# Two conditioning blocks moved into the output projection, and the order of the work between the gates and the projection

**Trace summary.** The page is one execution under the profiler, slowest core; times in us unless marked ns, Lnnn a source line. Parts: engine busy times, 40 slices in busy tenths (PEclk is TensorE's granted clock), DMA queues, the critical chain, the costliest instruction groups (busy, mean ns, idle before and its releaser), DMA issues.

```text
span 1339.0 us, 19202 instructions
## 1 busy us (share of the span) xinstructions
PE 1253.5 (94%) x8190; PEld 560.8 (42%) x8190; DVE 282.6 (21%) x560; ACT 196.2 (15%) x345; POOL 119.1 (9%) x178
## 2 busy tenths in 40 slices
PE   2899979949999999999999999999999999999976
PEld 1687957733333333333333333333333333333322
DVE  0652874684001000001000000001010010001027
ACT  3514252220000110000000000000001000100022
POOL 3010124010100000000000100000001001000000
PEclk8799988959999999999999999999999999999978
DMA  9654469299999999999999999999999999999974
GB/s 317 199 161 165 152 248 303 89 388 398 352 419 421 421 421 421 409 409 422 407 408 419 420 416 420 421 420 401 416 421 420 421 421 420 422 422 421 421 301 177
DMA packets 95077, 486.43 MB, mean 363 GB/s; under 512 B 13650, under 2 KB 21853, under 8 KB 45303
## 3 DMA queue, kind: packets, MB, share of 16 engines
q1 hardware_dynamic: 83306, 461.15, 85.8%
q0 software_dynamic: 8608, 20.82, 4.2%
q10 hardware_dynamic: 3076, 3.22, 0.7%
HBM read 470.26 MB, written 18.04 MB: 365 GB/s over the span
## 4 chain that ended last, share of the span: by engine, by line
PE 81%; DMA 8%; DVE 5%; SPq 3%; ACTq 1%; ACT 1%; issue 1%; DVEq 0%; POOLq 0%
PE psum L1917 61%; PE psum L1580 4%; PE psum L1575 2%; PE psum L1576 2%; PE psum L1577 2%; DMA raw<-in_moe_w_gate 2%; DMA raw<-in_moe_w_down 2%; SPq L489 2%; PE psum L1907 2%; DMA bd_x<-in_lru_wx 1%; ACTq L766 1%; DMA raw<-in_ada_w 1%; PE psum L2038 1%; PE psum L1737 1%; PE psum L1642 1%
## 5 line engine op out<-in xcount | busy, mean ns | idle before, releaser
L1917 PE MATMUL psum<-raw,xb 128*64 128x512 f32 (+1 forms) x1920 | 304.4, 513 | 0.4 <-DMA raw<-in_moe_w_gate 0.4
L1917 PE MATMUL psum<-raw,aT 128*64 128x512 f32 (+1 forms) x1728 | 301.1, 532 | 3.7 <-DMA raw<-in_moe_w_down 3.5
L1917 PE MATMUL psum<-raw,xa 128*64 128x512 f32 x1280 | 283.5, 595 | 0.0
L1501 DVE TENSOR_SCALAR act_t<-psum 128x512 f32<-128x512 f32 (+1 forms) x46 | 28.4, 642 | 873.4 <-PE psum L1917 873.4
L1917 PEld LDWEIGHTS psum<-raw,xb 128*64 128x64 f32 (+1 forms) x1920 | 100.4, 126 | 189.4 <-issue 175.4
L1917 PEld LDWEIGHTS psum<-raw,aT 128*64 128x64 f32 (+1 forms) x1728 | 98.4, 129 | 187.3 <-issue 167.0
L1917 PEld LDWEIGHTS psum<-raw,xa 128*64 128x64 f32 x1280 | 88.2, 137 | 169.7 <-issue 169.7
L673 POOL DMA_INDIRECT xrow<-h_scratch,gidx x24 | 27.5, 1144 | 464.6 <-PE psum L1580 430.5
L989 ACT ACTIVATE glu<-psum 128x512 f32<-128x512 f32 (+1 forms) x46 | 24.2, 559 | 292.1 <-PE psum L1917 292.1
L1575 PE MATMUL psum<-hT_hi,w_hi 128*128 128x260 f32 x208 | 59.3, 285 | 0.0
L1576 PE MATMUL psum<-hT_lo,w_hi 128*128 128x260 f32 x208 | 58.9, 283 | 0.0
(11 more groups left out here) (398 smaller groups left out, 925.2 us busy)
## 6 DMA issues: line engine op xcount, KB each, us to landing
raw<-in_moe_w_gate SPq DMA_DIRECT2D x128, 1024.0 KB, 26.2
raw<-in_moe_w_up SPq DMA_DIRECT2D x128, 1024.0 KB, 26.7
raw<-in_moe_w_down SPq DMA_DIRECT2D x128, 1024.0 KB, 26.9
raw<-in_ada_w SPq DMA_DIRECT2D x24, 1024.0 KB, 8.3
raw<-in_w_in SPq DMA_DIRECT2D x7, 1024.0 KB, 11.5
x<-in_x_prompt SPq DMA_DIRECT2D x2, 2048.0 KB
raw<-in_w_out SPq DMA_DIRECT2D x4, 1024.0 KB, 13.1
yrow_a<-y_scratch SPq DMA_DIRECT2D x2, 2048.0 KB, 10.9
```

What stands on the lines that cost most here:

```text
L1501: v.tensor_scalar(act_t[:, b, 0:bank.shape[1]], bank, 8.0, -6.0, ALU.min, ALU.max).then_inc(u_done, 1)
L1917: last = mm(out[w * g4:w * g4 + w, :], x, weights[:, 8 * w * g4:8 * w * g4 + 8 * w], start=start, stop=stop)
```

**Starting point.**

| what | value |
|---|---|
| median of 3 runs (lowest to highest) | 1341.56 us (1337.92 to 1342.29) |
| the profiled execution | 1340.82 us, of which span 1339.0 us |
| PE busy | 1253.5 us |
| DVE, ACT, POOL busy | 282.6, 196.2, 119.1 us |
| the projection's first matmul | 208.34 us |
| moved by DMA | 486.43 MB, mean 363 GB/s |

**Reference program.**

```python
mod = (silu(c) @ ada_w + ada_b)
sh1, sc1, g1, sh2, sc2, g2 = split(mod, 6)
h = rms_norm(x, norm1_g) * (1 + sc1) + sh1
z = h @ w_in                       # 1024 -> 1792
u_pool, v_conv, g_conv, x_lru, g_lru = split(z)
o_pool = pool_mixer(u_pool) * pool_scale             # 256 channels
o_conv = silu(layer_norm(depthwise_conv(v_conv * sigmoid(g_conv))))   # 256
o_lru  = rg_lru(x_lru) * gelu(g_lru)                 # 512; two gate products, sqrt, a scan
x = x + g1 * (concat(o_pool, o_conv, o_lru) @ w_out)
h = rms_norm(x, norm2_g) * (1 + sc2) + sh2
x = x + g2 * moe(h)                # router, top 4 of 32 experts, 1024 -> 1024 -> 1024
y = rms_norm(x, final_g)
```

**Modification.** It leaves the mathematics as it is.

- Blocks 10 and 11 (rows 6 and 7, `g2`) leave the list of chunks. `late_block` makes them after `project_out(1)` and `project_out(2)`; their four 1 MB pieces go to two buffers of the expert ring, and SP loads them behind the router's and the experts' biases, the third and fourth after a wait on `late_used`. ScalarE copies rows 6 and 7 behind the first two `h2T` copies; GpSimd stores each behind a spill of `x2`.
- On TensorE block 6 stands between `gates(2)` and `gates(3)`, and `pool_mix` behind block 9.
- On ScalarE the convolution's tanh stands ahead of `gates(2)`; row 3 and the first `hi` of `w_out` ahead of the pooling copies; those copies now also write the high half `oT` and `oS`.
- On VectorE `split_conv` stands between `before_root(2)` and `before_root(3)`, `scale_rows` behind both LRU groups; `split_pool` keeps only its subtraction; VectorE makes the low halves 0, 1 and 3.
- GpSimd makes the low half 2 alone, ahead of its stores of rows 4 and 5.

```diff
 WIN = D_IN // 256
-ADA_B = 16
+ADA_B = 12
+LATE = 4
 WOUT = 4
...
 SLOT = ([0, 1, 2, 3, 4, 5, 6, 7] + [0, 1, 2, 3] + [2, 5, 6, 7] + [4, 0, 1]
-        + [3, 5, 6, 7, 2, 4, 0, 1, 5, 6, 7, 1] + [3, 2, 4, 0])
-LOADS = [("mod", i) for i in range(13)] + [("out", 0), ("mod", 13), ("mod", 14), ("out", 1), ("out", 2), ("mod", 15), ("out", 3)]
+        + [3, 5, 6, 7, 2, 4, 0, 1] + [3, 2, 4, 0])
+LOADS = [("mod", i) for i in range(ADA_B)] + [("out", i) for i in range(WOUT)]
 STACK_SLOTS = (5, 6, 7)
...
                 sp.dma_start(bias_raw[E * r:E * r + E, 1, :], moe_b_up[0, :, h]).then_inc(bias_loaded, 16)
+            for c in range(LATE):
+                if c >= 2:
+                    sp.wait_ge(late_used, c - 1)
+                n = 4 + (ADA_B + c) // 2
+                sp.dma_start(raw2[:, 3 + c % 2, :].rearrange("p (k n) -> p k n", k=4),
+                             ada[:, 4 * (c % 2):4 * (c % 2) + 4, n * 512:(n + 1) * 512]).then_inc(raw_full[5 + c % 2], 16)
...
-            for n in range(8):
-                if n in (4, 5):
-                    g.wait_ge(ada_sc, n - 3)
-                else:
-                    g.wait_ge(ada_ev, 5 + n if n < 4 else 3 + n)
+            def mod_rows(n):
                 for j in range(4):
-                    g.dma_start(mod_d[:, 512 * n + P * j:512 * n + P * j + P], modst[32 * j:32 * j + NC, n % 2, :])                        .then_inc(mod_out[n % 2], 16)
-            for c in C_OUT[2:4]:
-                g.wait_ge(hi_done, split_no(c) + 1)
-                g.tensor_tensor(w_lo[:, SLOT[c], :], raw[:, SLOT[c], :], hi_slot(c).bitcast(F32), ALU.subtract)\
-                    .then_inc(lo_pool, 1)
+                    g.dma_start(mod_d[:, 512 * n + P * j:512 * n + P * j + P], modst[32 * j:32 * j + NC, n % 2, :])\
+                        .then_inc(mod_out[n % 2], 16)
+            for n in range(4):
+                g.wait_ge(ada_ev, 5 + n)
+                mod_rows(n)
+            c = C_OUT[2]
+            g.wait_ge(hi_done, split_no(c) + 1)
+            g.tensor_tensor(w_lo[:, SLOT[c], :], raw[:, SLOT[c], :], hi_slot(c).bitcast(F32), ALU.subtract)\
+                .then_inc(lo_pool, 1)
+            for n in range(4, 6):
+                g.wait_ge(ada_sc, n - 3)
+                mod_rows(n)
             for t in range(TT):
...
                 g.dma_start(x2_d[t * P:t * P + ROWS[t], :], x2[0:ROWS[t], t, :]).then_inc(x2_spill, 16)
+                if t < 2:
+                    g.wait_ge(ada_ev, 9 + t)
+                    mod_rows(6 + t)
             g.wait_ge(x2_spill, 16 * TT)
...
-                act.wait_ge(chunk_used, C_MOD[2 * n + 1] + 1)
+                if n < 6:
+                    act.wait_ge(chunk_used, C_MOD[2 * n + 1] + 1)
+                else:
+                    act.wait_ge(late_used, 2 * (n - 5))
                 if n >= 2:
...
             evict(6)
-            gates(2)
-            gates(3)
             for m in range(2):
...
                 ac.activation(W[:, 8 + m, :], W[:, 6 + m, :], ACT.Tanh, scale=0.5).then_inc(ln_sig, 1)
+            gates(2)
+            gates(3)
             roots(2)
...
             ada_rows(2)
+            ada_rows(3)
+            hi(C_OUT[0])
             for m in range(2):
                 act.wait_ge(pool_ps, m + 1)
-                ac.activation(two(sg_conv[:, m, :]), pair(4 + 2 * m), ACT.Copy, scale=cvp(34, m)).then_inc(pool_in, 1)
-            ada_rows(3)
-            hi(C_OUT[0])
-            hi(C_OUT[1])
-            ada_rows(6)
-            hi(C_OUT[2])
-            ada_rows(7)
-            hi(C_OUT[3])
+                link(ac.activation(two(sg_conv[:, m, :]), pair(4 + 2 * m), ACT.Copy, scale=cvp(34, m)))
+                rows, samples = by_tile(sg_conv[:, m, :])
+                ac.activation(oT[:, :, 0, m, :], rows, ACT.Copy)
+                ac.activation(oS[:, m, :], samples, ACT.Copy).then_inc(pool_in, 1)
+            for c in C_OUT[1:]:
+                hi(c)
...
                               ACT.Copy).then_inc(h2T_done, 1)
+                if t < 2:
+                    ada_rows(6 + t)
             act.wait_ge(exp_in, 1)
...
                     dve.wait_ge(pool_in, m + 1)
-                    o_split_of(m, sg_conv[:, m, :])
+                    rows, _ = by_tile(sg_conv[:, m, :])
+                    v.tensor_tensor(oT[:, :, 1, m, :], rows, oT[:, :, 0, m, :].bitcast(F32), ALU.subtract)\
+                        .then_inc(o_split, 1)
...
             before_root(2)
+            split_conv()
             before_root(3)
-            split_conv()
             after_root(2)
             lru_out(2)
+            after_root(3)
+            lru_out(3)
             scale_rows(4)
             scale_rows(5)
-            after_root(3)
-            lru_out(3)
             split_pool()
-            for c in C_OUT[0:2]:
-                lo(c)
+            for i in (0, 1, 3):
+                lo(C_OUT[i])
...
             def chunk(c):
-                if c in C_OUT[2:4]:
-                    pe.wait_ge(lo_pool, C_OUT.index(c) - 1)
+                if c == C_OUT[2]:
+                    pe.wait_ge(lo_pool, 1)
                 else:
-                    pe.wait_ge(lo_done, split_no(c) + 1)
+                    pe.wait_ge(lo_done, split_no(c) + (c < C_OUT[2]))
                 return hi_slot(c), w_lo[:, SLOT[c], :]
...
                     pe.wait_ge(cT_done, 1)
-                if n >= 10:
-                    pe.wait_ge(ada_sc, n - 9)
-                elif 2 <= n < 4 or n >= 8:
+                if 2 <= n < 4 or n >= 8:
                     pe.wait_ge(ada_ev, n - 1)
...
                     last.then_inc(chunk_used, 1)
+            def late_block(n):
+                pe.wait_ge(tail_read, 1)
+                outs = [bk[n % 2][32 * j:32 * j + NC, 0:P] for j in range(4)]
+                for j in range(4):
+                    mm(outs[j], bsel[:, n, :], adab[0:12, P * j:P * j + P], start=True, stop=False)
+                for kh in range(2):
+                    pe.wait_ge(raw_full[5 + kh], 16 * (SLOT.count(5 + kh) + n - 9))
+                    for k in range(4):
+                        for j in range(4):
+                            last = mm(outs[j], cT[:, 4 * kh + k, :], raw2[:, 3 + kh, 512 * k + P * j:512 * k + P * j + P],
+                                      start=False, stop=(kh == 1 and k == 3))
+                    last.then_inc(late_used, 1)
...
             gates(2)
+            ada_block(6, C_MOD[4])
             gates(3)
-            for n in range(2, 8):
+            for n in range(3, 6):
                 ada_block(4 + n, C_MOD[2 * n])
-                if n == 2:
-                    pool_mix(0)
-                    pool_mix(1)
-            pe.wait_ge(ada_ev, 10)
+            pool_mix(0)
+            pool_mix(1)
+            pe.wait_ge(ada_ev, 8)
             pe.wait_ge(ada_sc, 2)
...
                     pe.wait_ge(rs_loaded, 80)
-                if t >= 2:
+                if t < 2:
+                    pe.wait_ge(ada_ev, 9 + t)
+                else:
                     pe.wait_ge(logit_read, t - 1)
...
                     project_samples()
+                if t <= 2:
+                    late_block(9 + t)
                 if t >= 2:
```

More of the change, by code:

```diff
@@ L262, in trunk_program @@
         hi_done, lo_done, chunk_used = sem("hi_done"), sem("lo_done"), sem("chunk_used")
-        lo_pool = sem("lo_pool")
+        lo_pool, late_used = sem("lo_pool"), sem("late_used")
         m_full = [sem(f"m_full{i}") for i in range(NBUF)]
@@ L307, in trunk_program @@
         fetched = [sem(f"fetched{i}") for i in range(TT)]
-        sde_done, diag_done, rows_summed = sem("sde_done"), sem("diag_done"), sem("rows_summed")
+        sde_done, diag_done = sem("sde_done"), sem("diag_done")
         def cvp(row, m):
```

**Forecast.** Bound: experts' fixed-length transfer, started by the samples' products at 267.2. Block 10 done -0.2, cold stretch +1.2, block 11 +2.35 gave +3.4 us: 1344.2, said as 1345; range 1338.5 to 1351 (the case's own 1342.5 to 1347.5).

**Outcome.** Change in run time: +0.25%.

The changed kernel takes 1345.70 us (median of 20 runs, 1343.53 to 1349.81), the kernel before 1341.99 beside it: a ratio of 1.0025 with a 95% interval of 1.0016 to 1.0033, so 3.7 us more. The sum had said +3.4 and 1345. The execution profiled here took 1344.69 us, of which span 1342.9.

The account below looks back on a forecast made before the run.

Parts of the forecast that it names:

- The sum: At the samples' products' end: -0.2 for block 10 done, +1.2 cold, +2.35 block 11, +3.4 us in all; 1345.
- The projection starts earlier: On TensorE, the projection's first matmul at 198.4 against 208.34, 9.9 us earlier; its first two tiles end at 221.6.
- What replaces the wait: GpSimd's low half 2 takes 4.6 us from 197.4, then stores rows 4 and 5; first broadcast at 210.6, against 206.51.
- the second rival: GpSimd's low half is held up by VectorE's low halves, delay 0.9 to 5.4 us; long form 15 in 100.
- in-between form: GpSimd's low half runs between VectorE's low halves 0 and 1, ending 0.9 us late: +4.3, 1345.9.
- The wait in block 10: TensorE idles in block 10 for 6 to 9 us from 221.6, goes cold; the block ends at 231.4.
- The transfers: Broadcasts and small pieces until 221.6 to 223.9; late pieces issued near 218, the second landing at 229.5.
- The cold stretch and block 11: On TensorE behind block 10: transposes and next tile's beginning cold, +1.2 us (0 to 1.8); block 11 warm, +2.35.
- One to one to the end: Experts are a transfer of fixed length started by the projection's end; moving 267.2 moves the end equally.
- The first, late pieces in time: Rival: late pieces land before 222, block 10 follows the second tile at once, -5.2 us, 1336.4; 15 in 100.
- Its long form: VectorE keeps its three low halves in a row, GpSimd ends at 207.5: +8.8, 1350.4; 15 in 100.
- Row 7 and the first expert chunks: Rival: SP holds the chunks until row 7 is stored; each us beyond 261 costs one, up to 1352; 5 in 100.

Follow-up runs that it names:

- i: The kernel before, with only ScalarE's two tanh ahead of the gates and split_conv between before_root(2) and before_root(3); 1342.67 us, ratio 0.9995 to 1.0016.
- h: c_both with the old order back: tanh behind the gates, split_conv behind before_root(3), block 6 behind both gate products; 1341.82 us.
- c_both: The changed kernel with SP's first two late pieces ahead of its wait for the stored rows, and all four low halves on VectorE; 1336.43 us.
- a: The changed kernel with SP's loads of the first two late pieces moved ahead of its wait for the stored rows; 1339.53 us.
- f: The changed kernel with GpSimd storing rows 4 and 5 ahead of its low half, which stays on GpSimd; 1338.84 us.
- e: The changed kernel with the first three expert chunks held until the samples' products are done; 1345.48 us.
- g: The changed kernel with the old order back: tanh behind the gates, split_conv behind before_root(3), block 6 behind both gate products; 1347.92 us.
- d: The changed kernel without blocks 10 and 11 and their loads, so the output is not the reference's; 1337.49 us.
- b: The changed kernel with all four low halves of w_out on VectorE and none on GpSimd; 1340.63 us.
- j: c_both without blocks 10 and 11 and their four loads, so the output is not the reference's; 1332.08 us.

**Why the prediction was right, step by step.**

- **The projection starts earlier: right.** 9.1 us against 9.9, or 10.4 net of the profile's 1.3. It takes both parts: the order alone gives nothing (i), since the last conditioning piece holds the projection, and with the blocks out of the way but the old order (h) the start is 205.65, 202.3 net, where c_both has 197.9 net.
- **What replaces the wait: right in its result, by errors that cancel.** The first broadcast was to go out at 210.6 and went at 210.92. But GpSimd began its low half 2.0 us later than forecast (1.3 of it the lateness), and this took 6.33 us instead of 4.6, the second rival in its in-between form: GpSimd asked at 199.40, during VectorE's second half (to 201.27), ran alone, and VectorE's third half began after it. So the last store was issued 3.7 late; and it landed in 1.6 us, not 5.0, which gives 3.4 back. A landing read from a loaded stretch (DMA share 1.05) was carried into an idle one (0.06). That the number fits here is luck. The Trainium skill (SBUF — State Buffer, Who interferes with whom) says that of a VectorE instruction with two SBUF inputs and a GpSimd instruction that reads SBUF the second waits for the whole of the first. The trace agrees on both sides: 1.9 us of waiting in GpSimd's 6.33, and 4.4 in VectorE's 6.68 for its third half.
- **The wait in block 10: right in place and cause, too long.** It was to be 6 to 9 us and was 5.1: the second tile ended at 222.78 instead of 221.6, the block at 231.2 against 231.4.
- **The transfers: right.** The late pieces were issued at 218.33 (near 218) and the second landed at 229.37 (229.5), 10.5 us after its issue, as the second expert chunk did before. The 1.6 us that the sum took for the landing itself stand in no row and were not measured. Run a, which moves only them, gains 6.2 us, and f, which moves only the stores, 6.9.
- **The cold stretch and block 11: 3.55 predicted, 4.2 measured.** The mechanism was right, this term of the sum too small. From the start of the first transposes to that of the samples' products it is 264.03 - 231.19 = 32.8 us, before 260.20 - 231.56 = 28.6. Block 11 is 2.2 of it without a wait; the cold stretch costs 2.0 where I took 1.2 and had 1.8 as the bound.
- **The sum: right by the medians, smaller within the profiles.** It said +3.4; the medians give +3.7, with an interval of 2.1 to 4.4. Counted from `gates(2)`, block 10's end moves by -1.7 where the sum had -0.2, and the stretch behind it adds 4.2: +2.5, and +2.5 again in e, which has the same wait. So part of the close agreement is luck: the earlier end of block 10 and the longer cold stretch partly cancel. The 2.5 lies within the interval; whether the medians' other 1.2 us are noise, no run shows.
- **One to one to the end: right; its reason was wrong.** From the first expert product to the end every profile has 1041.3 to 1042.7 us (1041.8 before, 1041.9 after), whatever came ahead; and it starts 29.95 us behind the end of the samples' products both before and after (at 297.17 and at 301.00). I took that for a transfer of fixed length with its start at the samples' products. Run e shows slack for three chunks there. What moves the end is the start of the first expert's products behind the routing. Whether from 400 us on the DMA alone or TensorE as well sets the pace, no run here separates.
- **The rivals.** The first, late pieces in time, has its mechanism shown by a, c and f. Its price, 1336.4, is met by c (1336.43); but a and f, which have the pieces in time as well, stand at 1339.53 and 1338.84. Of its conditions the landing within 3 us came true (1.6) and was not enough, because the stores were issued late. The second came in its mild form, priced at 1345.9: the time of 1345.70 can't tell it from the sum's 1345, but the trace shows that the lock took place. Its long form showed only in g, at another place. Row 7 and the first expert chunks cost nothing: SP issued the chunks from 254.91, and by run e they were not needed even then.

**What to carry to other kernels.**

Work moved out of a stall takes its transfers along: ask where in each queue those now stand and what has to be done before the queue reaches them. Here two loads behind a wait for stored rows, and those rows' stores behind a subtraction of 6.33 us, gave back the whole lead of 9 us; swapping the subtraction and the stores returned 6.9. An edit's worth depends on what else holds the point: the order was worth nothing before the change, 2.2 us in the changed kernel and 5.4 in c_both.

**What the hardware showed that was not expected.**

The low half on GpSimd beside VectorE's costs both engines: four halves need 8.89 us on VectorE alone, but three of them 11.08 with the fourth on GpSimd. The landing of a small store follows the load: the eight stores of rows 4 and 5 (4.5 KB each) landed in a median of 1.6 to 1.7 us where the DMA share was 0.06 to 0.12 (the changed kernel, d, e, g), and in 4.4 to 5.1 where it was 0.76 to 1.04 (a, b, c, f, h, j). And the same stretch can begin at either clock. The projection starts after the same transposes and the same idle time of 1.98 us in c_both and in b, yet its first matmul took 0.47 in the one and 0.77 in the other (granted clock from 199 to 203 us: 1.00 and 0.50):

```profile
199.00:203.00 4.00, 4.00 (x19) 1.00 1.04 375
```

```profile
199.00:203.00 4.00, 2.50 (x6) 0.50 1.03 408
```

From the start to block 10's first product it is 22.6 us in c_both and 24.7 in b, without a wait on the way in either. It is 24.7 in f too, at 0.50 from 199.6 to 203.6 us. In a and h the clock had fallen before, in longer waits ahead of the transposes (3.11 and 5.62 us). So about 2 us of what separates c_both from b and f in these profiles is the clock at that one point; that of the other executions is not on record. Why it falls in some executions and not in others was not settled.
